# Two ScalarE jobs of the mLSTM projections given to GpSimd and VectorE

**Profiler page.** How to read it: one execution, slowest core, us unless ns; L and a number is a source line. 1 busy time by engine, 2 the same in 40 slices (tenths; PEclk the granted TensorE clock), 3 DMA queues, 4 the chain that set the end, 5 groups by cost and what they waited for, 6 DMA issues and landing times.

```text
span 4112.4 us, 73108 instructions; the slowest of 8 cores (4103.0 to 4112.4 us)
## 1 busy us (share of the span) xinstructions
PE 3939.7 (96%) x24102; PEld 2071.8 (50%) x24102; DVE 1964.6 (48%) x4961; ACT 1723.5 (42%) x3691; POOL 865.8 (21%) x1121
## 2 busy tenths in 40 slices
PE   4799899999999999999999999999999999999999
PEld 2444444555554445445455555444544546665544
DVE  3654444445553344445444555334454545455511
ACT  3464556555430025555655543002555563334300
POOL 2443331111110053333011111005333301011100
PEclk9999999999999999999999999999999999999999
DMA  8353411543316630011123210663001100100254
GB/s 218 82 86 58 75 46 39 177 131 101 88 53 218 220 111 27 24 37 36 41 94 118 93 47 31 217 220 113 24 29 37 36 21 22 42 36 28 73 181 157
DMA packets 137394, 358.41 MB, mean 87 GB/s; under 512 B 15040, under 2 KB 64576, under 8 KB 122432
## 3 DMA queue, kind: packets, MB, share of 16 engines
q1 hardware_dynamic: 120816, 318.01, 23.6%
q0 software_dynamic: 16208, 35.72, 5.9%
HBM read 295.02 MB, written 102.76 MB: 97 GB/s over the span
## 4 chain that ended last, share of the span: by engine, by line
PE 86%; DMA 4%; issue 3%; DVE 3%; ACT 3%; POOL 1%; SPq 0%; DVEq 0%; ACTq 0%; POOLq 0%
PE PP L1189 16%; PE PP L1095 15%; PE PP L681 10%; PE PP L763 8%; PE PP L725 8%; PE PP L776 7%; PE PP L989 6%; PE PP L948 6%; PE PP L801 2%; DMA xnd<-arena 2%; DMA arena<-c_rope 1%; PE PP L1059 1%; PE PP L1062 1%; ACT arena L462 1%; PE PP L468 1%
## 5 line engine op out<-in xcount | busy, mean ns | idle before, releaser
L770 ACT ACTIVATE arena<-PP 128x1024 bf16<-128x1024 f32 x768 | 770.6, 1026 | 153.7 <-PE PP L763 152.4
L1095 PE MATMUL PP<-WR,hT 128*128 128x512 bf16 x3072 | 696.2, 379 | 0.3
L1189 PE MATMUL PP<-WR,mixT 128*128 128x512 bf16 x3072 | 669.4, 379 | 0.0
L681 PE MATMUL PP<-WR,hT 128*128 128x512 bf16 (+1 forms) x3072 | 570.0, 327 | 11.8 <-DMA WR<-w_A 10.6
L1189 PEld LDWEIGHTS PP<-WR,mixT 128*128 128x128 bf16 x3072 | 298.9, 98 | 352.8
L763 PE MATMUL PP<-mixT 128*128 128x512 bf16 x1536 | 458.4, 380 | 7.5 <-ACT arena L770 6.4
L1095 PEld LDWEIGHTS PP<-WR,hT 128*128 128x128 bf16 x3072 | 298.7, 98 | 320.4 <-issue 0.8
L776 PE MATMUL PP<-arena,mixT 128*128 128x512 bf16 x1536 | 457.6, 380 | 2.4 <-ACT arena L770 2.4
L725 PE MATMUL PP<-hT,WR 128*128 128x512 bf16 x1536 | 408.8, 381 | 33.8 <-DMA WR<-w_Z 21.0
L681 PEld LDWEIGHTS PP<-WR,hT 128*128 128x128 bf16 x3072 | 297.4, 98 | 244.8 <-issue 16.5
L659 POOL TENSOR_TENSOR mixT<-arena 128x384 f32<-128x384 f32 (+1 forms) x192 | 196.3, 1023 | 914.2 <-DVE arena L640 882.2
(11 more groups left out here) (155 smaller groups left out, 4598.6 us busy)
## 6 DMA issues: line engine op xcount, KB each, us to landing
arena<-x SPq DMA_DIRECT2D x192, 256.0 KB, 3.3
y<-arena SPq DMA_DIRECT2D x192, 256.0 KB, 3.5
mixT<-x SPq DMA_DIRECT2D x38, 1024.0 KB, 7.6
arena<-c_rope SPq DMA_DIRECT2D x192, 128.0 KB, 2.0
WR<-wd_OUT SPq DMA_DIRECT2D x12, 2048.0 KB, 10.4
xnd<-arena SPq DMA_DIRECT2D x32, 512.0 KB, 3.1
arena<-xnd SPq DMA_DIRECT2D x32, 512.0 KB, 5.3
WR<-wd_QKV SPq DMA_DIRECT2D x8, 2048.0 KB, 8.4
```

Of the source, the lines that this page charges most:

```text
L681: S.group('pe', [(lambda kc=kc: P.matmul(pv[:, 0:ncol], hT[:, kc, T * 128:(T + 1) * 128], W[:, kc, c0:c0 + ncol], start=(kc == 0), stop=(k ...
L770: S.op('act', lambda: A.activation(PT[t % NPT].ap, spair[t % 2][:, 0:1024], AF.Exp, scale=128.0 ** -0.5), reads=spn[t % 2], writes=[PT[t % ...
L1095: S.group('pe', [(lambda kc=kc: P.matmul(bank(b), hT[:, kc, csl(c)], W[:, kc, 0:512], start=(kc == 0), stop=(kc == KC - 1))) for kc in ran ...
L1189: S.group('pe', [(lambda kc=kc: P.matmul(bank(b), mixT[:, kc, csl(T)], W[:, kc, 0:512], start=(kc == 0), stop=(kc == KC - 1))) for kc in r ...
```

**Old kernel.**

- time, median of 3 runs: 4118.76 us (4115.62 to 4427.08)
- time of the profiled execution: 4113.87 us
- its span, slowest core: 4112.4 us (cores 4103.0 to 4112.4)
- granted TensorE clock: 0.992 to 0.994 of full speed
- TensorE matmul busy: 3939.7 us (96%)
- VectorE busy: 1964.6 us (48%)
- ScalarE busy: 1723.5 us (42%)
- GpSimd busy: 865.8 us (21%)
- chain that ended last: TensorE 86%, DMA 4%, issue 3%, VectorE 3%, ScalarE 3%, GpSimd 1%

**Computes.**

```python
y = xf * lax.rsqrt(jnp.mean(xf * xf, axis=-1, keepdims=True) + EPS) * g     # rmsnorm, 2048 wide
...
num = jnp.einsum('bhts,bhsv->bhtv', qk, vv) + si[..., None] * jnp.einsum('bhtd,bhdv->bhtv', qq, C)
...
C_new = sc[..., None, None] * C + jnp.einsum('bhs,bhsd,bhsv->bhdv', we, kk, vv)
n_new = sc[..., None] * n + jnp.einsum('bhs,bhsd->bhd', we, kk)
```

**Patch.** In `prenorm` the second half of the scaling is issued to VectorE, as a multiplication by the row's factor, and no longer to ScalarE. In `state` the bf16 copy of the backward state is made by GpSimd and no longer by ScalarE. Planned times stay as they were.

```diff
@@ prenorm
-                    (900, lambda: rms3(xf[i], xnm, i, 1)),
+                    (900, lambda: rms3(xf[i], xnm, i, 1, 'dve')),
@@ mlstm_states, state(c)
-                S.op('act', lambda: A.copy(Csb.ap[:, c - 1, :], Ub.ap), reads=[Ub],
+                S.op('pool', lambda: G.tensor_copy(Csb.ap[:, c - 1, :], Ub.ap), reads=[Ub],
                      writes=[Csb.part(514 * (c - 1), 514 * c)])
```

**Estimate beforehand.** The prediction took TensorE to bound the kernel, with 36.4 us of its waits within reach; a third going, about 12 us, gave 4118.8 - 12, about 4107 us, with a range from 4088 to 4126 us.

**Outcome.** Run time went down by 0.6%.

The changed kernel took 4092.44 to 4094.95 us where the kernel before took about 4116 us: a ratio of 0.994, 95% interval 0.9917 to 0.9962, that is about 25 us (16 to 34) less. The time lies inside the range of the prediction, and the gain is about twice the 12 us that it named.

What follows compares the result with a forecast made beforehand.

Steps and rivals of the forecast that it cites:

- TensorE bounds the kernel, and other engines matter only where a matmul waits: Whole kernel: TensorE busy 96% of the span, 86% of the last-ending chain; ScalarE and VectorE count only where matmuls wait.
- the third sequence gained next to nothing: Third sequence, which scales no next input ahead: predicted to gain next to nothing.
- The store and the next square come about 1.1 us earlier per tile: Scaling of the next input: with both halves side by side, store and next square come about 1.1 us earlier per tile.
- Fewer copies ahead of the value copies on ScalarE as a second source: ScalarE's queue in the states-and-values stage: fewer copies stand before the value copies; counted toward the gain, no separate size.
- A third of the 36.4 us goes, about 12 us: TensorE's waits for value copies (30.2 us) and key transposes (6.2 us): a third estimated to go, about 12 us.
- The 36.4 us of waits as the most that could be given back: State product and key transpose waits, 30.2 and 6.2 us, 0.9% of the span: the change cannot give back more.
- The way to the other side: VectorE's scaling half waits for GpSimd's power, delaying a key transpose about 1 us in each of 32 tiles: about 4150 us.
- The reading that the waits come from a square that stands behind its store: Scaling of the next input: ScalarE's next square waits for the previous tile's store, 7.13 us; TensorE stands for 3.78 us.

**Why the prediction was right in direction and half right in size.**

The main cause. The kernel got about 25 us faster (ratio 0.994, interval 0.9917 to 0.9962) because the two halves of the next input's scaling now run side by side on ScalarE and VectorE. Square, power, scaling, store and the store's landing form a loop, since the square writes its unused elements into the tile that the store reads. Before, the loop took 9.29 us per tile against a plan of 8 us, ScalarE idled before its squares with the value copies queued behind them, and TensorE waited for those. After, it takes 8.51 us. With the half moved alone the ratio was 0.9939, the whole gain; with the state copy moved alone it was 0.9977. With the work left where it was and the square's unused output given a tile of its own the ratio was 0.9916, about 35 us less than before, with ScalarE's busy time in the six stages that scale nearly unchanged (185.93 us against 188.15); with that tile the change added nothing that can be measured (0.9912).

Point by point:

- TensorE bounds the kernel, and other engines matter only where a matmul waits: right. ScalarE lost 95 us of work and the kernel 25 us. A stage that scales nothing took 44.7 us before and 44.5 us after, although 14 copies had left ScalarE in it; so the third sequence gained next to nothing, as forecast.
- The store and the next square come about 1.1 us earlier per tile: right in kind, somewhat large. Measured 0.78 us per tile (9.29 to 8.51), on five or six tiles in a row, each late by what the one before was late.
- Fewer copies ahead of the value copies on ScalarE as a second source: not borne out in the change as made. The copy moved alone gave 0.9977 (0.996 to 0.9994), so there may be something in it while the halves stand one after the other, but beside the moved half it added nothing that can be measured.
- "A third of the 36.4 us goes, about 12 us": this is the step that failed, a term sized too small. Of the 36.4 us that the state product and the key transpose waited on core 5, 16.3 us went, nearly half; and about 6 of the 36.4 us never came from the scaling, as stages that scale nothing have them too. The third had no row behind it; the rows to use were the squares' distances against the plan. At 9.29 us per turn against 8 the fifth tile is about 5 us late, so 0.78 us off each turn takes some 3 us off the last ones (an estimate from these distances).
- The 36.4 us of waits as the most that could be given back: wrong in kind, though no run passed it, since a wait can cost more than its own length. After a wait of 3.07 us TensorE's granted clock was 0.51 for a 3.5 us stretch, and eight matmuls that take 1.89 us at full clock took 3.00 us. On core 5 four of the six stages had a mean clock of 0.97 or 0.98 before and one, at 0.95, after; length times missing clock is 6.5 us before (70.3 x 0.02 + 50.2 x 0.03 + 66.9 x 0.03 + 51.4 x 0.03) and 3.5 us after (70.7 x 0.05). Waits and clock, 16.3 and about 3 us, make up some 19 of the 21.5 us that the six stages lost; the rest is not attributed. With the square's own tile it is plainer: 26.8 us of waits went and the six stages lost 35.9 us, of which the clock's 6.5 us make up the greater part of the difference. What core 5 lost outside the six stages, 5.5 us, is not attributed either; on the mean of cores 4 to 7 the whole span lost 20.2 us and the six stages 21.4 us, so it is no effect that the other cores share.
- The way to the other side, key transposes held up about 1 us in each of 32 tiles because VectorE waits for GpSimd: it did not come. VectorE waited for the power 15 times, 7.7 us in all, but TensorE's wait for the keys only went from 6.2 us in 5 waits to 8.3 us in 3, and 7.5 us of it is one wait in the first stage. That one stands behind the store again, and not behind GpSimd, as core 5's timeline after shows:

```profile
732.64 1.91 ACT L451 ACTIVATE arena<-mixT 128x2048 bf16<-128x2048 f32 x1 [9.36 <-DMA xnd<-arena]
...
734.75 0.15 DVE L455 TENSOR_SCALAR stats<-stats 128x1 f32<-128x1 f32 x1 [7.80 <-ACT arena L451]
...
737.19 0.26 PE L962 MATMUL PP<-cb,arena 128*128 128x128 bf16 x1 [7.50 <-DVE arena L969]
```

  The square waited 9.36 us for the store, VectorE's statistics 7.80 us for the square, and the key copies behind them held up TensorE. With the half moved alone this wait was 6.8 us and with the copy moved alone 3.2 us; with the square's own tile it was 2.8 us, and 4.0 us with the whole change on top. Why it is longer where the half has moved was not tried.

The reading that the waits come from a square that stands behind its store was in the prediction and is what the runs confirmed; what was missed is that this was a cycle with a rate of its own.

**What to carry to other kernels.**

When an in-order engine waits for a store before a cheap step, follow the dependence once around: if it closes into a loop, compare the loop's time per turn with the pace at which its work is planned, for lateness adds up over the turns. Look then for the edge that is no real dependence, such as an unused output written into a shared tile: cutting it here gave about 35 us, where taking 95 us of busy time off ScalarE gave 25. And price a wait of TensorE with the matmuls behind it, which may run at the lower clock.

**What the runs showed of the hardware that was not expected.**

GpSimd's copy nearly doubles when it meets VectorE's scaling. In the changed kernel 18 of core 5's 180 copies overlap the scaling of a half and take 782 to 795 ns; no other takes more than 407 ns, and with the copy moved alone, so that there is no scaling on VectorE to meet, the longest of 180 is 407 ns. One such pair, from the timeline of core 5 after:

```profile
2305.86 0.75 DVE L463 TENSOR_SCALAR arena<-mixT,stats 128x1024 bf16<-128x1024 f32 x1
2306.08 0.78 POOL L982 CAST arena<-arena 128x257 bf16<-128x257 f32 x1 [1.06 <-DVE arena L980]
```

The copy starts 0.22 us into the scaling and ends 0.25 us after it. VectorE's instruction is not longer for it: median 748 ns, as against 742 to 744 ns before. On five cores one copy starts about 0.03 us ahead of a scaling, and there it is the scaling that is longer. From core 7 after:

```profile
756.76 0.40 POOL L982 CAST arena<-arena 128x257 bf16<-128x257 f32 x1
756.79 0.92 DVE L463 TENSOR_SCALAR arena<-mixT,stats 128x1024 bf16<-128x1024 f32 x1 [0.16 <-POOL stats L457]
```

The Trainium skill, "SBUF — State Buffer", section "Who interferes with whom", says that certain VectorE instructions and GpSimd share a pair of ports, and that whichever issues second waits until the other is done. These rows agree in which of the two is longer, in both orders (0.78 us for the copy, 0.92 us for the scaling); that the ports are the reason, no run here shows. It cost the kernel nothing visible: VectorE's next state update waited 8.5 us in 12 waits for the copy, and 8.0 us in 12 waits before.

The clock was the other surprise: a wait of some 3 us can be followed by a stretch at half clock, 0.51 in the rows above. Not every wait is: on the same core before, one of 3.0 us (at 1008.6 us) left its stage's mean clock at 1.00. What sets the two apart was not tried.
